# Two sparse-attention layers: one gate chunk dealt over eight attention steps, Silu's table a step sooner, rope with both operands in PSUM, convolution taps in index and top-k steps

### What is the reference?

```python
for l in range(DEPTH_2):                                   # 2
    proj = jnp.einsum('bld,de->ble', h, w_in[l])
    a, g, zc, q, k, v, za, qi, ki, wi = jnp.split(proj, IN_SPLITS, axis=-1)
    y_conv = conformer_conv_branch(a, g, zc, conv_w[l], conv_b[l], conv_ln_g[l], conv_ln_b[l])
    #   a*sigmoid(g) -> 31-tap depthwise convolution -> layer norm -> silu -> * silu(zc)
    q, k, qi, ki = rope(q), rope(k), rope(qi), rope(ki)    # heads of 64; ki has one head
    # per query: score = sum over 8 heads of relu(qi . ki * c) * wi; the causal top 68 keys are kept
    y_attn = dsa_sparse_attention(q, k, v, qi, ki, wi, topk) * jax.nn.silu(za)
    y = jnp.einsum('ble,ed->bld', jnp.concatenate([y_conv, y_attn], axis=-1), w_out[l])
    h = layer_norm(DEEPNORM_ALPHA * h + y, post_ln_g[l], post_ln_b[l])
```

### What was edited?

- `z_chunks`: za2 is run one contraction step behind each of the attention steps 8 to 15; za3 stays whole behind the last step. `chunk` gets `first` and `end`.
- The Silu table is loaded (`warm`) behind attention step `DSA_N`, and Silu of `szc` runs a step ahead of the last; the Exp table is loaded in the seventh fill step.
- Rope: ACT copies each source into a PSUM bank (`beside`), `rope_cos` reads it there, and `rope_sin` is the remainder. In the top-k rounds the rope of round r is done in round r+1, its two parts around one tap; the last `rope_sin` comes behind attention step 0.
- Taps: done up to 56 by the ropes (52 before), 104 by the index steps (92), 111 by top-k (92), the rest in attention steps 3 to 6 (before: in steps 0 to 9). The layer norm of the convolution is a step sooner (`CLN_STEP`).
- `sel`: the first step of tile 0's mask is held in PSUM; tile 1's mask is made behind attention step 2. The first head's relu of a tile stays in PSUM.
- The turns of v come in fill steps 3 to 5 and no longer behind the eighth.

```diff
 DSA_LAG = 2
-CLN_STEP = [10, 10]
+CLN_STEP = [9, 9]
 FIRST_TREE = (15, 8, 4, 2, 1)
...
-Z_EARLY = 6
 IDX_FIRST = [("q", 0), ("q", 1)]
...
 TAPS_AT_GATE = {1: 18, 2: 23}
-TAPS_AT_ROPE = [36, 40, 44, 48, 52]
-TAPS_AT_IDX = {s: 52 + 5 * (s // 2 + 1) for s in range(1, 16, 2)}
+TAPS_AT_ROPE = [36, 41, 46, 51, 56]
+TAPS_AT_IDX = {s: 56 + 6 * (s // 2 + 1) for s in range(1, 16, 2)}
+TAPS_AT_TOP = {r: 104 + r for r in range(1, 8)}
+TAPS_AT_ATT = {3: 115, 4: 118, 5: 121, 6: 124}
...
-    n = DSA_N[l] + DSA_LAG + 1
-    m = 8 - Z_EARLY
-    return [("zc" if z < 4 else "za", z % 4) for z in range(Z_EARLY + s * m // n, Z_EARLY + (s + 1) * m // n)]
+    n = DSA_N[l]
+    return [("za", 2, s - 8, s - 7)] if 8 <= s < 8 + DC else [("za", 3, 0, DC)] if s == n + DSA_LAG else []
+TURN_AT = {3: 0, 4: 1, 5: 2}
 ORDER = [(n, i) for n, k in (("c0", 2), ("c1", 2), ("kpe", 1)) for i in range(k)]
...
     ORDER += [(f"L{_l}kw", 0), part(f"L{_l}qi", 0), (f"L{_l}kw", 1)]
-    ORDER += [part(f"L{_l}{n}", i) for n, i in [("qi", 1), ("qi", 2), ("qi", 3)] + IDX_FIRST + IDX_FILL + ROPE_FILL]
-    ORDER += [(f"L{_l}vt", i) for i in range(3)]
-    ORDER += [part(f"L{_l}{n}", i) for s in range(DSA_N[_l] + DSA_LAG + 1) for n, i in z_chunks(_l, s)]
+    ORDER += [part(f"L{_l}{n}", i) for n, i in [("qi", 1), ("qi", 2), ("qi", 3)] + IDX_FIRST + IDX_FILL]
+    for _i, (_n, _m) in enumerate(ROPE_FILL):
+        ORDER += [part(f"L{_l}{_n}", _m)] + ([(f"L{_l}vt", TURN_AT[_i])] if _i in TURN_AT else [])
+    ORDER += [part(f"L{_l}{n}", i) for s in range(DSA_N[_l] + DSA_LAG + 1) for n, i, _, end in z_chunks(_l, s) if end == DC]
     ORDER += [part(f"L{_l}wo", c) for c in range(DC)]
...
-            def chunk(name, m, x, t0=0, ready=None, free=None):
+            def chunk(name, m, x, t0=0, ready=None, free=None, first=0, end=DC):
...
                 rows = hi_w.shape[2]
-                for i in range(DC):
+                for i in range(first, end):
                     if ready:
...
                                  hi_x[:, i, t0:], lo_x[:, i, t0:], i == 0, i == DC - 1)
-                done(last)
+                if end == DC:
+                    done(last)
...
                         pe.wait_ge(sem("relu"), 16 * l + s - 1)
+                    if s % HEADS == 2:
+                        pe.wait_ge(sem("score"), 16 * l + s - 1)
                     mm(PS[:, 2 + s % 2, 0:nk], qir[:, h // 2, q0:q0 + nq], kir[:, h % 2, 0:nk], start=True, stop=True)\
...
                     rope("q", 8 * l + i, q2[:, i, q_from:L] if i < 4 else k2[:, i - 4, :], 4)
-                out_of_psum(pe, *part(f"{T}v", 3))
-                for x, (t0, n) in enumerate(KEY_CHUNKS):
-                    g = CHUNK[f"{T}vt", x]
-                    bank_free(g)
-                    for c in range(4):
-                        last = nc.tensor.transpose(PS[0:n, BANK[g], c * P:(c + 1) * P], vT2[:, c, t0:t0 + n], ident)
-                    done(last)
+                    if i in TURN_AT:
+                        t0, n = KEY_CHUNKS[TURN_AT[i]]
+                        g = CHUNK[f"{T}vt", TURN_AT[i]]
+                        bank_free(g)
+                        out_of_psum(pe, *part(f"{T}v", 3))
+                        for c in range(4):
+                            last = nc.tensor.transpose(PS[0:n, BANK[g], c * P:(c + 1) * P], vT2[:, c, t0:t0 + n], ident)
+                        done(last)
...
                         t, h, _, q0, nk = dsa_step(i)
-                        if i >= 2:
-                            pe.wait_ge(sem(f"{A}_masked"), i - 1)
+                        if i:
+                            pe.wait_ge(sem(f"{A}_masked"), max(i - 1, 1))
+                        if i < HEADS:
+                            pe.wait_ge(sem("q_roped"), 8 * l + 5 + i // 2)
                         b = PS[:, 2 + i % 2, 0:nk]
...
-                pe.wait_ge(sem("q_roped"), 8 * (l + 1))
+                pe.wait_ge(sem("q_roped"), 8 * l + 7)
                 out_of_psum(pe, f"{T}vt", 2)
...
                         last.then_inc(sem(f"sum_{T}cln"), 1)
-                    for n, m in z_chunks(l, s):
-                        chunk(*part(f"{T}{n}", m), X, q_from)
+                    for n, m, first, end in z_chunks(l, s):
+                        chunk(*part(f"{T}{n}", m), X, q_from, first=first, end=end)
...
                         round_after(*part(f"{T}a", c))
+                def beside(i, src):
+                    rows, n = src.shape
+                    af(PS[0:rows, 2 + i % 2, 0:n], src, ACT.Copy).then_inc(sem("beside"), 1)
+                def beside_chunk(i, name, m, n, rows=P):
+                    g = CHUNK[name, m]
+                    act.wait_ge(sem("chunk_done"), g + 1)
+                    if i < 2:
+                        out_of_psum(act, *part(f"{T}a", 0))
+                    else:
+                        act.wait_ge(sem("i_roped"), 5 * l + i - 1)
+                    beside(5 * l + i, PS[0:rows, BANK[g], 0:n])
+                def beside_q(i):
+                    if i >= 2:
+                        act.wait_ge(sem("q_roped"), 8 * l + i - 1)
+                    beside(i, q2[:, i, q_from:L] if i < 4 else k2[:, i - 4, :])
+                beside_chunk(0, f"{T}kw", 0, L, rows=HD)
                 take(f"{T}kw", 0, kiT[0:HD + HEADS, :], rows=HD + HEADS)
+                beside_chunk(1, *part(f"{T}qi", 0), n_q)
                 take(*part(f"{T}qi", 0), qiT[:, 0, q_from:L], n=n_q)
...
                 for i in range(1, 4):
+                    beside_chunk(1 + i, *part(f"{T}qi", i), n_q)
                     take(*part(f"{T}qi", i), qiT[:, i, q_from:L], n=n_q)
...
                         act.wait_ge(sem("score"), 16 * l + s - 1)
-                    af(relu[:, s % 2, 0:nk], PS[:, 2 + s % 2, 0:nk], ACT.Relu, scale=IDX_SCALE)\
+                    b = PS[:, 2 + s % 2, 0:nk]
+                    af(relu[:, s % 2, 0:nk] if h else b, b, ACT.Relu, scale=IDX_SCALE)\
                         .then_inc(sem("relu"), 1)
...
                         take_acc(0)
+                out_of_psum(act, *part(f"{T}k", 3))
+                act.wait_ge(sem("relu"), 16 * (l + 1))
+                for i in range(2):
+                    beside_q(i)
                 for i, (n, m) in enumerate(ROPE_FILL):
                     take_proj(n, m)
+                    if i in TURN_AT:
+                        rows = KEY_CHUNKS[TURN_AT[i]][1]
+                        take(f"{T}vt", TURN_AT[i], v2[0:rows, TURN_AT[i], :], rows=rows, n=512)
+                    if i < 6:
+                        beside_q(i + 2)
+                    if i == 6:
+                        warm(ACT.Exp)
                     if i >= 4 and l == 0:
...
                                 .then_inc(sem("meta_q"), 1)
-                for x, (t0, n) in enumerate(KEY_CHUNKS):
-                    take(f"{T}vt", x, v2[0:n, x, :], rows=n, n=512)
                 def dsa_attention(i):
...
                     dsa_attention(s)
+                    if s == DSA_N[l]:
+                        out_of_psum(act, *part(f"{T}zc", 3))
+                        warm(ACT.Silu)
+                    if s == DSA_N[l] + 1:
+                        af(szc[:, :, q_from:L], szc[:, :, q_from:L], ACT.Silu).then_inc(sem("z_gates"), 1)
                     if s == DSA_N[l] + DSA_LAG:
-                        out_of_psum(act, *part(f"{T}za", 2))
-                        af(szc[:, :, q_from:L], szc[:, :, q_from:L], ACT.Silu).then_inc(sem("z_gates"), 1)
                         for c in range(CC):
...
                                bias=vec("conv_ln_b_2", 4 * l + c)).then_inc(sem("c_silu"), 1)
+                        out_of_psum(act, *part(f"{T}za", 2))
                         af(sza[:, 0:3, q_from:L], sza[:, 0:3, q_from:L], ACT.Silu).then_inc(sem("z_gates"), 1)
-                    for n, m in z_chunks(l, s):
+                    for n, m, _, end in z_chunks(l, s):
+                        if end < DC:
+                            continue
                         last = (n, m) == ("za", 3)
...
                     ins = v.tensor_tensor(dst, ta[r, i % 2, 0:n], PS[r, bank + i % 2, 0:n], ALU.add)
+                    at += dst.shape[0]
+                ins.then_inc(sem(f"{tag}_roped"), 1)
+            def rope_cos(i, j, rows, t0, n):
+                dve.wait_ge(sem("beside"), j + 1)
+                v.tensor_tensor(rope2_a[0:rows, i % 2, 0:n], PS[0:rows, 2 + i % 2, 0:n], cosT[0:rows, t0:t0 + n], ALU.mult)
+            def rope_sin(tag, i, k, dsts, t0, n):
+                rows = sum(dst.shape[0] for dst in dsts)
+                rot_ = PS[0:rows, 4 + i % 2, 0:n]
+                dve.wait_ge(sem(f"{tag}_rope"), k + 1)
+                v.tensor_tensor(rot_, rot_, sinT[0:rows, t0:t0 + n], ALU.mult).then_inc(sem(f"{tag}_rope_out"), 1)
+                dve.wait_ge(sem(f"{tag}_rope_out"), k + 1)
+                at = 0
+                for dst in dsts:
+                    r = slice(at, at + dst.shape[0])
```

(56 more changed lines are left out.)

### What does the profiler show before the change?

One profiled execution on the slowest core, in us unless ns is written; L12 is line 12 of the kernel. 1 busy time (PEld: TensorE's weight loads), 2 busy tenths in 40 slices (PEclk: granted clock), 3 DMA queues, 4 the chain that ended last, 5 costly groups with the idle time before them and its releaser, 6 DMA issues.

```text
span 940.0 us, 16844 instructions
## 1 busy us (share of the span) xinstructions
PE 880.9 (94%) x6755; PEld 842.9 (90%) x6755; DVE 520.5 (55%) x1090; ACT 465.8 (50%) x899; POOL 618.3 (66%) x360
## 2 busy tenths in 40 slices
PE   5999999999999998999999979999899899998996
PEld 4994999899989898999999979999788799997896
DVE  3304111489928537654331125879974659799655
ACT  5435656633356436544444444444557554545672
POOL 4712655545557997999999887776843877665142
PEclk9999999999999999999999998999999989998988
DMA  8523643333433455456546671744220527455001
GB/s 264 171 78 104 209 134 108 119 128 97 135 111 101 149 182 177 136 185 204 193 139 172 193 220 57 223 137 138 87 90 2 180 60 226 141 157 197 1 1 45
DMA packets 134477, 128.07 MB, mean 136 GB/s; under 512 B 6496, under 2 KB 132064, under 8 KB 134400
## 3 DMA queue, kind: packets, MB, share of 16 engines
q1 hardware_dynamic: 133920, 126.20, 43.0%
q10 hardware_dynamic: 480, 0.79, 0.3%
HBM read 125.80 MB, written 1.05 MB: 135 GB/s over the span
## 4 chain that ended last, share of the span: by engine, by line
PE 80%; DVE 8%; POOL 4%; ACT 4%; DMA 2%; issue 2%; DVEq 0%; ACTq 0%
PE PS L596 21%; PE PS L598 21%; PE PS L597 21%; PE PS L814 3%; POOL w_lo L1115 3%; PE PS L587 2%; DMA ring<-in_w_in 1%; PE PS L1004 1%; PE PS L975 1%; PE PS L947 1%; ACT w_hi L1238 1%; DVE zoneB L1968 1%; PE PS L780 1%; DVE zoneB L1682 1%; DVE PS L1913 1%
## 5 line engine op out<-in xcount | busy, mean ns | idle before, releaser
L1115 POOL TENSOR_TENSOR w_lo<-ring,w_hi 128x1024 fp32r<-128x1024 f32 (+1 forms) x235 | 539.7, 2310 | 248.8 <-ACT w_hi L1238 238.0
L596 PE MATMUL PS<-x_hi,w_hi 128*128 128x256 f32 (+2 forms) x1560 | 461.9, 296 | 20.1 <-POOL x_lo L1125 8.4
L598 PE MATMUL PS<-x_hi,w_lo 128*128 128x256 f32 (+2 forms) x1560 | 448.5, 288 | 0.0
L597 PE MATMUL PS<-x_lo,w_hi 128*128 128x256 f32 (+2 forms) x1560 | 447.6, 287 | 0.0
L596 PEld LDWEIGHTS PS<-x_hi,w_hi 128*128 128x128 f32 (+1 forms) x1560 | 298.7, 192 | 24.9 <-issue 21.2
L597 PEld LDWEIGHTS PS<-x_lo,w_hi 128*128 128x128 f32 (+1 forms) x1560 | 298.1, 191 | 1.5 <-issue 0.2
L598 PEld LDWEIGHTS PS<-x_hi,w_lo 128*128 128x128 f32 (+1 forms) x1560 | 298.2, 191 | 0.0
L1238 ACT ACTIVATE w_hi<-ring 128x1024 fp32r<-128x1024 f32 (+2 forms) x233 | 235.5, 1014 | 84.1 <-PE PS L598 79.2
L1913 DVE SCALAR_TENSOR_TENSOR PS<-zoneA,cols,PS 128x256 f32<-128x256 f32 x240 | 98.6, 483 | 0.2
L1221 ACT ACTIVATE zoneA<-PS 128x272 f32<-128x272 f32 (+3 forms) x76 | 29.4, 387 | 134.4 <-PE PS L598 134.4
L1221 ACT ACTIVATE zoneB<-PS 128x256 f32<-128x256 f32 (+4 forms) x115 | 40.9, 379 | 89.2 <-DVE PS L1880 39.1
(11 more groups left out here) (283 smaller groups left out, 1194.3 us busy)
## 6 DMA issues: line engine op xcount, KB each, us to landing
ring<-in_w_in SPq DMA_DIRECT2D x58, 1024.0 KB, 5.4
ring<-in_w_ffn_in SPq DMA_DIRECT2D x22, 1024.0 KB, 5.1
ring<-in_w_out SPq DMA_DIRECT2D x12, 1024.0 KB, 5.1
ring<-in_w_ffn_out SPq DMA_DIRECT2D x16, 704.0 KB, 4.6
ring<-in_w_mla_o SPq DMA_DIRECT2D x4, 1024.0 KB, 5.3
ring<-in_w_hg_o SPq DMA_DIRECT2D x4, 1024.0 KB, 5.1
ring<-in_w_kv_b SPq DMA_DIRECT2D x2, 1024.0 KB, 5.2
ring<-in_w_q_b SPq DMA_DIRECT2D x2, 768.0 KB, 4.5
```

The source lines that it names most:

```text
L596: mm(out_, hi_w, hi_x, start=start, stop=False)
L597: mm(out_, hi_w, lo_x, start=False, stop=False)
L598: return mm(out_, lo_w, hi_x, start=False, stop=stop)
L1115: sub(lo_w, src, hi_w, ALU.subtract).then_inc(sem("w_lo"), 1)
```

### What were the times without the change?

| what | value |
|---|---|
| time, median of 3 runs (lowest to highest) | 940.99 us (939.26 to 941.46) |
| the profiled execution: own time / span | 941.85 / 940.0 us |
| mean granted clock of PE | 0.974 |
| busy share of the span: PE, DVE, ACT, POOL | 94%, 55%, 50%, 66% |
| layer 0 / layer 1 of the sparse layers, about | 580 to 752 / 764 to 940 us |
| PE busy 598 to 668 us / 668 to 680 us / 707 to 722 us | 70.0 of 70 / 8.22 of 12 / 12.82 of 15 us |
| PE busy 850 to 864 us / 891 to 904 us | 11.19 of 14 / 10.63 of 13 us |
| DVE busy 646 to 668 us / 668 to 680 us | 21.28 of 22 / 11.35 of 12 us |

### Faster or slower?

The edit hardly moved the run time (-0.44%).

The changed kernel takes 935.99 us (median of 10 runs, 933.73 to 937.75) against 939.92 us before (10 runs, 938.56 to 941.46): ratio 0.9956, 95% interval 0.9944 to 0.9968. In a second set of runs it took 934.94 against 940.78 us, ratio 0.995 (0.9932 to 0.9967). It is faster by about 4 to 6 us; the forecast was 930.5 us.

A forecast was written before the change was run, and what follows sets the result against it. PE was taken to set the pace until its fill ran out, then DVE to hold attention back; gains of about 7 and 6 us, less 2.5 us for couplings, made 10.5 us, so 930.5 us, range 926 to 937.5.

The forecast's parts named there:

- The cosine product at 0.44 us in place of 1.02 us: Layer 0's DVE stretch before attention: cosine product with a PSUM operand falls from 1.016 to 0.441 us; eight save about 4.5 us.
- Attention 4.5 us sooner in layer 0, 3.5 us in layer 1, limited by TensorE's fill work: Start of attention: about 4.5 us sooner in layer 0, where PE's fill sets the new limit, about 3.5 us in layer 1.
- About 2 us more in the first attention steps: Attention steps 0 to 7, paced by DVE: 13 of 32 taps stay; with deferred rope and mask, about 2 us saved a layer.
- Dealing out za2 leaves PE's work unchanged; the earlier norm and Silu table give perhaps 0.7 us at the end: End of attention: dealing za2 over steps costs PE nothing; earlier norm and Silu table gain perhaps 0.7 us.
- Clock: Attention steps 0 to 7: PE was granted 0.69 of its clock while DVE paced, 9.96 us busy in 10; no gain priced.
- The 2.5 us taken off for couplings: Whole kernel: discount of 2.5 us from about 7 and 6 us of gain, leaving 10.5 us.
- The strongest way to the other side, ACT's copies stalling PE at each rope: At the 26 ropes: ACT's copies wait in turn, a 0.6 us DVE lag each stalls PE, about 944 us; slower given 0.07.

### Why the prediction missed: the front gained about as forecast, the tail gave part of it back

The change made the kernel faster by 0.44% (939.92 to 935.99 us; in a second set 940.78 to 934.94 us), where 10.5 us, over 1%, were forecast. The main cause of the gain is the shorter VectorE chain ahead of attention and in its first steps: with the rope, taps, masks, turns of v and sooner norm, but neither dealing out za2 nor loading Silu's table sooner, the kernel took 936.49 against 940.78 us (ratio 0.9963). These parts were not run one by one. The main cause of the missing part, as far as it is shown, is the tail, from the last score of attention to the turns of its output, where TensorE does much of its work at half its clock (granted clock 0.64 and 0.67 in the two layers, 1.00 and 0.64 before). The changed kernel with 36 idle matmuls in these tails ran them at 1.00 and took 930.97 us, 4 us less than the changed kernel beside it. More than half of that came in layer 1, whose tail had the low clock before the change too.

- *The cosine product at 0.44 us in place of 1.02 us.* Right: 1,016 to 441 ns with its source in PSUM. The Trainium skill, page "SBUF — State Buffer", section "SBUF: two separate sides", states that a VectorE operation with two SBUF inputs and a GpSimd operation that reads SBUF exclude each other for a whole instruction. The trace agrees: the cosine products of the top-k stretch, with two SBUF inputs, took 0.44 to 1.90 us before, the longest one beside a GpSimd subtraction of 2.38 us; with one SBUF input eight took 0.44 us each after.
- *Attention 4.5 us sooner in layer 0, 3.5 us in layer 1, limited by TensorE's fill work.* Nearly in size: the first mask step came 4.0 and 2.8 us sooner. The limit named was not the one: in layer 0 TensorE, out of fill, still waits 0.90 us for VectorE's first mask step.
- *About 2 us more in the first attention steps.* Right in size: by the ninth mask step, whose score runs ahead of za2's first step, the layers were 6.2 and 5.1 us ahead, 2.2 and 2.3 us beyond the start. That makes 11.3 us, where the terms were 12. In part this was luck: 19 fewer taps of 0.42 us are 8 us of VectorE's time, and the forecast does not work out how 2 us come of them.
- *"Dealing out za2 leaves PE's work unchanged; the earlier norm and Silu table give perhaps 0.7 us at the end".* This, the forecast's term for the end of attention, is the step that failed: it put a gain of 0.7 us a layer where the layers lost time. From the last score to the output's turns layer 0 lost 3.2 us and layer 1 1.2 us beyond the step of za2 still to come; the start of the output projection gave 1.2 us back in layer 0. In layer 0 PE's two waits there were 1.06 and 0.60 us (0.38 and 0.84 before), and its granted clock, 1.00 before, was 0.64, about 3.4 us of full speed over 9.50 us (an estimate). Dealing out za2 is not needed for the loss. It did move ACT's copy of za2 and the rounding of a weight piece (0.38 and 1.04 us) to just ahead of the copy that PE waits for. With these two moved behind the last attention step the kernel took 933.11 us (ratio 0.9921) and layer 0's turns came 4.8 us sooner, but layer 1's no sooner. With za2 whole again the kernel took 935.96 us (ratio 0.9952, against 0.9956), with the half clock in the same tail of layer 0. Dealing alone, on the kernel before, made that one slower: 947.17 against 941.13 us.
- *Clock.* The forecast noted 0.69 of the clock in the first steps but gave its return no price, nor asked where the low clock would go. In layer 0 before, it fell (679 to 687 us) on steps that VectorE paced, 1.40 us apart at either level, so it cost little; after, those steps ran at 1.00, and it fell on za3, which PE paces. The mean over the whole run hardly moved (0.974 and 0.976 in the two traces).
- *The 2.5 us taken off for couplings.* The right kind of caution, but less than was given back: 11.3 us by the ninth mask steps, 6.6 us at the ends of the layers in the traces, 4 to 6 us in the medians. That the time lies within the stated range of 926 to 937.5 us is owed to the range's width; no term stood for the tail's loss.
- *The strongest way to the other side, ACT's copies stalling PE at each rope.* It did not come: PE has no listed wait from the first index rope to the last rope of the fill in layer 0 (596.8 to 673.9 us), nor from the first index rope of layer 1 to its first mask step (781 to 856 us).

What stays open: why the clock falls in one tail and not in another; whether the kernel before would gain from idle matmuls as well, and so how much of their 4 us the change itself had cost; and the sooner norm, which was not taken out alone. The kernel with za2 whole and the one with the copy and rounding moved gained alike in their traces but not in their medians; nor do the medians' 4 to 6 us match the 6.6 us that the two layers gained in the traces, of which the one before is of a run longer than the median and the one after of the shortest.

### What carries over to other kernels?

When a pacing engine is relieved, follow the gain to the end of the stage: work that finishes later there brings its copies and roundings along (here 0.38 and 1.04 us), and these stand in order on an engine whose next result is awaited. Ask also where TensorE's low clock lay before; here it was nearly free under VectorE's pace, and after the change it lay on TensorE's own work. A few matmuls whose result is not used, put into the stretch in question (here 36), tell at little cost whether the clock is what is missing; put them into the kernel before as well, to see how much of it the change had cost.

### What did the runs show of the hardware that was not expected?

- Adding 36 matmuls to a kernel whose PE is busy 94% of the span made it 4 us faster; the granted clock of the tails went from 0.64 and 0.67 to 1.00 and 1.00.
- The listed waits alone do not tell where the clock falls: waits of 0.38 and 0.84 us in layer 0's tail left it at 1.00 before, a wait of 1.06 us stood ahead of its fall after, and in the kernel with za2 whole it fell to 0.50 in that tail, where the one listed wait was 0.3 us.
- A 16-column VectorE operation with one SBUF tensor and a column of scalars in SBUF took 1.56 us beside a GpSimd subtraction of 2.35 us and ended with it; with that subtraction moved away it took 0.23 us.
